# Projection weights of a hybrid streaming-encoder layer: from f32 loads that convert on the way to a bf16 copy in DRAM

## The diff under test

Four bf16 scratch tensors in DRAM are added. After the modulation stage the pool queue copies `w_in`, `w_o`, `w_up` and `w_down` into them, DRAM to DRAM with conversion, in pieces of 128 rows by up to 2048 columns. The projections then load from the bf16 copies, on the SyncE queue, which waits before the first load of each weight until its copy is complete. The `ada_w` loads stay as they are.

```diff
+        scr = lambda n, sh: nc.dram_tensor(n, list(sh), BF16, kind="Internal").ap()
+        w_in_b, w_o_b = scr("w_in_b", [D, INW]), scr("w_o_b", [D, D])
+        w_up_b, w_down_b = scr("w_up_b", [D, 2 * DFF]), scr("w_down_b", [DFF, D])
...
-            self.S.dma("pool", lambda e: e.dma_start(out=view, in_=src_ap), reads=[], writes=[slot.b])
+            q = "sp" if src_ap.dtype == BF16 else "pool"
+            self.S.dma(q, lambda e: e.dma_start(out=view, in_=src_ap), reads=[], writes=[slot.b])
             return slot, view
+
+        conv_done = {}
+
+        def convert(name, src, dst):
+            R, Cc = src.shape
+            for r0 in range(0, R, 128):
+                for c0 in range(0, Cc, 2048):
+                    c1 = min(Cc, c0 + 2048)
+                    self.S.dma("pool", lambda e, r0=r0, c0=c0, c1=c1: e.dma_start(out=dst[r0:r0 + 128, c0:c1], in_=src[r0:r0 + 128, c0:c1]))
+            conv_done[name] = {sk: v for sk, v in self.S.dma_val.items() if sk[1] == "pool"}
+
+        def need_conv(name):
+            waits = []
+            for sk, v in conv_done[name].items():
+                if self.S.seen["sp"].get(sk, 0) < v:
+                    self.S.seen["sp"][sk] = v
+                    waits.append((sk, v))
+            if waits:
+                self.S.prog["sp"].append((waits, None, False))
...
+        convert("w_in", w_in, w_in_b)
+        convert("w_o", w_o, w_o_b)
+        convert("w_up", w_up, w_up_b)
+        convert("w_down", w_down, w_down_b)
...
         def w_in_block(c0, ncols):
-            return wload_k(w_in[:, c0:c0 + ncols], 8 if ncols > 256 else 16)
+            need_conv("w_in")
+            return wload_k(w_in_b[:, c0:c0 + ncols], 8 if ncols > 256 else 16)
...
-                    wk = wload_k(w_up[:, blk * 128:blk * 128 + 512], 8)
+                    need_conv("w_up")
+                    wk = wload_k(w_up_b[:, blk * 128:blk * 128 + 512], 8)
...
-                    wk = wload_k(w_up[:, DFF + blk * 128:DFF + blk * 128 + 512], 8)
+                    wk = wload_k(w_up_b[:, DFF + blk * 128:DFF + blk * 128 + 512], 8)
...
-                proj_residual(w_down[c_lo * 128:c_hi * 128, :], nk, lambda k: actT_c(k)[1][:, 0:Tn_], [qn, kn, vT], Tn_,
+                need_conv("w_down")
+                proj_residual(w_down_b[c_lo * 128:c_hi * 128, :], nk, lambda k: actT_c(k)[1][:, 0:Tn_], [qn, kn, vT], Tn_,
                               gate_groups, xtiles, 256, nk // 2)
...
-            proj_residual(w_o, NFC, lambda k: mixT.ap[:, k, 0:Tn_], [mixT], Tn_, gg1, xt, 512, 8)
+            need_conv("w_o")
+            proj_residual(w_o_b, NFC, lambda k: mixT.ap[:, k, 0:Tn_], [mixT], Tn_, gg1, xt, 512, 8)
```

## What the kernel has to compute

```python
mod = (jax.nn.silu(c) @ ada_w + ada_b).reshape(B, N_MOD, D_MODEL)[:, :, None, :]
h = rms_norm(x, norm1_w) * (1 + scale1) + shift1
proj = h @ w_in                                   # 2048 x 5648
...                                               # conv + gated DeltaNet (8 heads), windowed attention (8 heads)
x = x + gate1 * (jnp.concatenate([o_d, o_a], axis=-1) @ w_o)          # 2048 x 2048
h2 = rms_norm(x, norm2_w) * (1 + scale2) + shift2
u = h2 @ w_up                                     # 2048 x 11264
u_c = causal_dwconv(jnp.concatenate([ffn_prev, u], axis=1), ffn_conv_w) + ffn_conv_b
gt, up = jnp.split(u_c, 2, axis=-1)
x = x + gate2 * ((jax.nn.silu(gt) * up) @ w_down)                     # 5632 x 2048
```

## Where the time went without the edit

| what | value |
|---|---|
| time, median of 2 runs | 14505.22 us (14445.01 to 14565.43) |
| the profiled execution's own time | 14611.9 us |
| its span, slowest core (range over the cores) | 14610.3 us (14430.9 to 14610.3) |
| TensorE busy, its clock granted on the slowest core | 54%, 0.645 |
| VectorE, ScalarE busy | 33%, 25% |
| DMA queue of GpSimd | 855632 packets, 703.31 MB, 34.7% of 16 engines |
| DMA queue of SyncE | 24320 packets, 61.69 MB, 1.3% |
| chain that ended last | TensorE 37%, VectorE 25%, ScalarE 19%, issue 11%, DMA 6% |
| of it, loads of `w_up` and of `ada_w` | 3% and 2% |

### Profiler output for the unedited kernel

The page is one execution under the profiler, slowest core; times in us unless marked ns, Lnnn a source line. Parts: engine busy times, 40 slices in busy tenths (PEclk is TensorE's granted clock), DMA queues, the critical chain, the costliest instruction groups (busy, mean ns, idle before and its releaser), DMA issues.

```text
span 14610.3 us, 137944 instructions; the slowest of 8 cores (14430.9 to 14610.3 us)
## 1 busy us (share of the span) xinstructions
PE 7875.9 (54%) x46678; PEld 4979.4 (34%) x46678; DVE 4789.3 (33%) x10473; ACT 3588.1 (25%) x6724; POOL 670.6 (5%) x745
## 2 busy tenths in 40 slices
PE   1455455454556645585565845567355752544454
PEld 1334344242433325242352423434143331332222
DVE  0333323333332243232433323332333224332423
ACT  0221321313212231222212222131311222213322
POOL 1000000000001000010000100001000000000000
PEclk9655555656558775686657766577655775556666
DMA  9211201213107740185404843068411772202343
GB/s 151 37 21 12 32 15 18 35 15 46 24 12 107 112 61 4 28 125 84 58 1 63 117 68 47 1 92 113 70 21 16 100 115 29 36 16 38 55 65 58
DMA packets 880645, 773.83 MB, mean 53 GB/s; under 512 B 39184, under 2 KB 873424, under 8 KB 873552
## 3 DMA queue, kind: packets, MB, share of 16 engines
q0 software_dynamic: 855632, 703.31, 34.7%
q1 hardware_dynamic: 24320, 61.69, 1.3%
HBM read 1445.76 MB, written 22.92 MB: 101 GB/s over the span
## 4 chain that ended last, share of the span: by engine, by line
PE 37%; DVE 25%; ACT 19%; issue 11%; DMA 6%; DVEq 1%; ACTq 1%; POOL 0%; SPq 0%; another core or an unknown queue 0%; POOLq 0%
PE ps_psA L197 14%; PE ps_psG L197 12%; PE ps_psH L197 5%; DVE sb_cacc L221 5%; ACT L206 4%; DVE sb_rsd L229 3%; DMA sb_wslot<-w_up 3%; PE ps_psT L200 3%; ACT sb_hT L206 3%; ACT sb_rsd L206 2%; ACT sb_cacc L206 2%; DMA sb_wslot<-ada_w 2%; ACT sb_f L206 2%; DVE sb_rsd L221 2%; DVE sb_f L229 2%
## 5 line engine op out<-in xcount | busy, mean ns | idle before, releaser
L197 PE MATMUL ps_psA<-sb_hT,sb_wslot 128*128 128x384 bf16 (+1 forms) x14144 | 3122.5, 393 | 861.6 <-ACT sb_f L225 416.7
L197 PEld LDWEIGHTS ps_psA<-sb_hT,sb_wslot 128*128 128x128 bf16 x14144 | 1619.6, 116 | 2307.6 <-issue 1437.8
L206 ACT ACT_TABLE_LOAD x554 | 710.8, 1283 | 1513.3 <-DVE sb_cacc L221 443.3
L213 DVE TENSOR_TENSOR sb_xres<-sb_xres,ps_psT 128x128 f32<-128x128 f32 (+1 forms) x864 | 248.0, 287 | 2025.5 <-PE ps_psT L200 2025.5
L197 PE MATMUL ps_psT<-sb_sqb,sb_onesb 128*128 128x384 bf16 (+1 forms) x206 | 91.1, 442 | 1365.6 <-ACT sb_sqb L206 1365.6
L197 PE MATMUL ps_psG<-sb_N,sb_M 64*64 64x64 f32 (+1 forms) x5312 | 626.6, 308 | 318.3 <-DVE sb_Pm L213 264.0
L206 ACT ACTIVATE sb_f<-ps_psA,sb_modT 128x384 f32<-128x384 f32 (+2 forms) x480 | 215.1, 448 | 2066.4 <-PE ps_psA L197 2047.7
L197 PEld LDWEIGHTS ps_psG<-sb_N,sb_M 64*64 64x64 f32 (+1 forms) x5312 | 574.8, 216 | 373.5 <-issue 373.5
L200 PE MATMUL ps_psT<-sb_ident,sb_f 128*128 128x128 f32 (+1 forms) x864 | 288.5, 334 | 705.7 <-ACT sb_f L206 353.1
L197 PE MATMUL ps_psG<-sb_Pm,sb_N 64*64 64x64 f32 (+1 forms) x5312 | 620.2, 307 | 59.6 <-ACT sb_N L225 58.7
L229 DVE RECIPROCAL sb_rsd<-sb_rsd 128x384 f32<-128x384 f32 (+1 forms) x206 | 515.5, 2502 | 340.0 <-ACT sb_rsd L206 340.0
(11 more groups left out here) (192 smaller groups left out, 10373.3 us busy)
## 6 DMA issues: line engine op xcount, KB each, us to landing
sb_wslot<-w_up POOLq DMA_DIRECT2D x264, 1024.0 KB, 12.8
sb_wslot<-w_in POOLq DMA_DIRECT2D x178, 1024.0 KB, 13.1
sb_wslot<-w_down POOLq DMA_DIRECT2D x96, 768.0 KB, 10.3
sb_wslot<-w_down POOLq DMA_DIRECT2D x96, 640.0 KB, 9.0
sb_wslot<-ada_w POOLq DMA_DIRECT2D x48, 1024.0 KB, 22.3
sb_wslot<-w_o POOLq DMA_DIRECT2D x48, 1024.0 KB, 12.7
sb_xres<-xm SPq DMA_DIRECT2D x17, 1024.0 KB, 5.9
ym<-sb_xres SPq DMA_DIRECT2D x17, 1024.0 KB, 14.6
```

Of the source, the lines that this page charges most:

```text
L197: return self.op("pe", lambda e: e.matmul(out, lhsT, rhs, start=start, stop=stop), r, w, inc)
L206: return self.op("act", lambda e: e.activation(out=out, in_=in_, func=func, scale=scale, bias=bias, **kw), r, w)
L213: return self.op(eng, lambda e: e.tensor_tensor(out=out, in0=a, in1=b, op=op), r, w)
```

## Measured

The kernel now needs 2.3% more time.

The changed kernel takes 14845.19 us (median of 11 runs, 14804.33 to 14931.13) against 14502.27 us before: a ratio of 1.0229, 95% interval 1.0194 to 1.0264. It is slower, by about 340 us (whether by over 2%, the interval leaves just open), and the time lies above the predicted range.

A forecast was written before the change was run, and what follows sets the result against it. Weight streaming was taken to bind in few places, with TensorE and the convolution work on ScalarE and VectorE nearly as long. 14505 + 172 + 40 - 134 = 14583, say 14585 us; range 14390 to 14800.

The forecast's parts named there:

- the predicted range: Time of the whole changed kernel: 14390 to 14800 us, with 14585 us expected.
- Streaming returns about 134 us: Weight loads of the projections: smaller, faster loads save the 133.6 us that TensorE really waits for w_up.
- the 438 us that the chain books to these loads: Loads of w_up in the up-projection: 3% of the span on the chain, mostly falling to an almost equally long parallel path.
- The copy of `w_in` delays the first product by 172 us: Start: the copy queues behind the ada_w loads, moving the first in-projection product from 408 to about 580 us.
- 220 was assumed: Start: the time in us taken for the w_in copy, which writes 23.1 MB.
- its bounds of 151 and 321 us: Copy of w_in at the start: 151 us at 153 GB/s (ada_w stretch), 321 us at 72 GB/s (store to DRAM).
- the 10 assumed: Start: the first load after the w_in copy takes about 10 us.
- The other copies, beside the first one or two super-tiles, cost 40 us: First one or two super-tiles: 77.8 MB of copies share engines with small loads, adding an estimated 40 us.
- The strongest way to the other side: Start and first two super-tiles: copies at store pace or below, start losing 273 us or more, about 14830 us in all.
- The 72 GB/s: Slow pace considered for the copies at the start, from a store to DRAM of 1.05 MB in 14.6 us.
- The loads on the SyncE queue, behind stores and loads of x, are hidden by the normalisation: SyncE queue: weight loads stand behind stores and loads of x, but normalising the next tokens hides them; no cost added.

## Looking back

### Why the prediction was wrong

The main cause of the measured outcome, a kernel that is slower by 2.3%: the copies of `w_o`, `w_up` and `w_down` run beside the first super-tile's loads of `w_in` and hold them back. With these copies moved to where nothing loads, the ratio to the kernel before fell from 1.0229 to 1.0053, about 255 us; in the traces of core 5 the second super-tile then starts 294 us earlier (1134 against 1429 us). The second cause is the wait for the copy of `w_in` itself, 181 us by the times of the kernels with and without it (158 us by the traces of core 5, 1134 against 976 us). Against both stand about 100 us that the bf16 streaming returns.

- *Streaming returns about 134 us, the waits of TensorE for `w_up`, and not the 438 us that the chain books to these loads.* The size came near, and that was luck; the place was wrong. With no copy at the start and bf16 streaming in the main super-tiles the kernel took 14363.6 us against 14464.19, 101 us less. The waits for `w_up` did vanish (115 us on core 2), but in the changed kernel the waits for ScalarE's part of the convolution work grew by 105 us on the same core. In the kernel without a copy at the start, core 2 ends 83 us earlier than before, and only 13 us of this lie in the up-projections. Some 60 us lie between the super-tiles, where the store of the results and the load of the next tokens together take about 14 us of the chain instead of 26: before, loads of `w_in` ran beside them. The prediction had no term for this.
- *The copy of `w_in` delays the first product by 172 us.* Right: 181 us by the times. The copy took 262 us where 220 was assumed, its bounds of 151 and 321 us held, and in the kernel in which nothing else was copied beside it, it was done at 559 us and the first load then took 7.9 us, near the 10 assumed.
- *The other copies, beside the first one or two super-tiles, cost 40 us.* This is the step that failed, a term of the sum that was mis-sized: it measured 255 us by the ratios, 294 us by the start of the second super-tile. The mechanism was named, small loads that share the engines with large copy packets, but the 40 us had no working behind it. The copies write 77.6 MB, and at the 124 to 153 GB/s of stretches with full engines before the change they fill the engines for 510 to 630 us, over the whole in-projection of the first super-tile, so the question was what share a load gets meanwhile. The trace answers it: from 610 to 700 us the copies had 1451 packets and the loads 1453, one for one, while a packet of a copy was six times as large. A load of 1 MB took about 100 us there, where the median over the whole run is 7.8 us. With copy packets cut to 1 KB, at the same pace of copying, it took 34 us, and the ratio to the kernel before was 1.0100 instead of 1.0229.
- The page "DMA: Bandwidth & Descriptors" of the Trainium skill says, in "Queues, rings and completion order", that each DMA engine takes the queues that have work in turn, a packet at a time. The trace agrees, with 1451 packets against 1453 in 90 us. By this rule the size of the copy's packets sets the price of a load, and the 40 us did not go by it.
- *The strongest way to the other side: the copies run at the pace of stores, and the first two super-tiles crawl, 14830 us.* The time came out there, and the first product did start about 280 us later (401.6 against 679.4 us on core 2), but not in that way. The copies ran at about 102 GB/s (100.7 MB from 340 to 1330 us) and not at 72, and they ended before the second super-tile's first product at 1411 to 1439 us; only the first crawled, and about 100 us of the late start were the first load. The 72 GB/s came from the median of the stores of results, 14.6 us for 1 MB, with loads of `w_in` beside them; in the changed kernel their median on the same core is 6.5 us. The turn-taking does not need slow copies, only long packets.
- *The loads on the SyncE queue, behind stores and loads of x, are hidden by the normalisation.* Right: after the first super-tile no wait on `w_in` is left, and the only new one is 9.7 us on `w_o`. The prediction saw in this order only a cost to be hidden; most of the streaming's gain lies at this very place.

### What to carry to other kernels

A one-time conversion put at the start is paid there in full where the first work waits for it. Its gain is neither the DMA time saved nor the waits that vanish, since a path of nearly the same length takes their place; look also at the other transfers on the chain that the old loads ran beside. Where bulk copies and small loads share the DMA engines, price a load by turns: its packets times the time of one packet of each queue (here 62 us for a load, an estimate, and twice or three times that with others in line; the nine loads beside the copies landed after 67.5 to 166.2 us). Put such copies into stretches that load nothing; here that turned a loss of 2.3% into a gain of 0.65%.

### What the runs showed of the hardware

- DMA engines shared themselves between the GpSimd queue and the SyncE queue by packets, one for one, not by bytes: 1451 packets and 9.04 MB of the copies against 1453 packets and 1.47 MB of the loads from 610 to 700 us.
- Conversion from DRAM to DRAM kept its pace when its rows shrank from 4 KB to 1 KB: the copy of `w_in` took 262 us with either.
- A store of results on the SyncE queue took 17.9 us on the chain with loads of `w_in` beside it, and 8.0 us where these stood behind it in the queue.
- While the copies ran, SyncE itself was held up at issue. The nine loads of `w_in_b` in the first super-tile kept it busy for a median of 15.0 us each and up to 91.5 us; over the whole run the median is 0.47 us. Here are the two answers for these issues (duration ns min/median/max), of the stretch from 340 to 1100 us and of the whole run:

```profile
L353 SPq DMA_DIRECT2D sb_wslot<-w_in_b x9: 360/14978/91487, 602.0 to 890.7; - x9
```

```profile
L353 SPq DMA_DIRECT2D sb_wslot<-w_in_b x189: 359/469/91487, 602.0 to 12758.3; - x189
```
